# Adding a chain step's additive term inside TensorE's own bank, for both directions

## The chip, the cores and the metric

One Trainium2 chip, all 8 cores, one launch. Every core runs the same instructions on its own data: seven cores take a window of the latent sequence each, the eighth the prompt. The time is device microseconds of the slowest core; what is compared is the time of the whole kernel before and after the change.

## The reference

One step of a two-layer diffusion backbone: RMSNorm with adaLN, a mixer, a gated feed-forward network with a short convolution, twice. The mixer of layer 0 is a bidirectional gated DeltaNet beside a short gated convolution. Its chunked recurrence is what the change touches; per head and chunk of 64 tokens:

```
def step(s, inp):
    qg_i, kg_i, u_i, w_i, attn_i, gl_i = inp
    v_new = u_i - jnp.einsum("bhcd,bhde->bhce", w_i, s)
    o_i = (jnp.einsum("bhcd,bhde->bhce", qg_i, s)
           + jnp.einsum("bhcs,bhse->bhce", attn_i, v_new))
    s = s * gl_i[..., None, None] + jnp.einsum("bhcd,bhce->bhde", kg_i, v_new)
    return s, o_i
```

Written for the state alone, a chunk maps s to A s + B, with A = gl I - kg^T w and B = kg^T u. It runs from the first chunk on for one direction and from the last chunk back for the other.

## The kernel before

A core computes the outputs of its own 128 tokens (tile 0). The other 384 tokens of its window (three tiles, six chunks, NPOS = 6) serve only to bring the two states to its own tile: a chain of six steps for each direction c, on [128, 4 heads, 128] in float32. Direction 0 takes the chunks as pos = 0 to 5, direction 1 as pos = 5 to 0. A chunk counts in one direction only; a mask of 0 or 1 (`chain_mask`) says whether the state moves there or passes as it is.

Each engine has its program written out by hand, with semaphores between them. PSUM has 8 banks; `plan_banks` hands them out in turn (six of them in this stretch), `begin` waits until the last reader of a bank has let go, `filled` and `emptied` name the semaphores of a bank's writer and reader.

The stretch around the change, in the order of each engine's program:
- TensorE: the products u and w of the three tiles (`uw`, L700); then for each tile two groups "A" (L709) and two groups "B" (`products`, L660), one for each chunk of the tile; then `row(0)` (L720), which needs the diagonal that GpSimd makes; then the chain, per step one group of four products for each direction (L660), with three products of the short convolution (L728) behind steps 0 and 1; then the products with the last states: kS, qS, vn, o, Sn.
- VectorE: blocks of the adaLN product (`ada`, L1245, paced by DMA); then per tile `amat` = gl I - A (eight instructions, L1478) and, for each of the two chunks and both directions, one masked copy into `bmat` (L1489): bmat = mask x B + bmat, where `bmat` already holds (1 - mask) x the start state. Then the chain: per step and direction one instruction (L1497), cur = mask x (A s) + bmat, and one adaLN block behind each step. Then the update of `vbo` (L1505).
- ScalarE: copies `uw` out of PSUM (L999), later the row (L1006).
- GpSimd: the gated keys `kgz` (L1185), six scaled start states for direction 1 (L1143; those for direction 0 were made earlier), the diagonal for `row(0)` (L1196), `vbo` (L1201), and `kgo` (L1206), which overwrites part of `uw` and so waits for the last B.
- SP's queue: the loads of the adaLN blocks, each as soon as VectorE has read the block four before; after the own tile's state is done, the feed-forward weights.

The code's feed-forward layers come behind all this and take the second half of the time.

Of the kernel before, what the change touches and what calls it, by code (L numbers as in the profile page):

```python
# [18 lines left out]
P = 128  # L19
D = 1024  # L20
KD = D // P
NH, DK = 4, 128
# [64 lines left out]
def plan_banks():  # L87

    used, uses = [0] * 8, {}
    turn, turns = 0, 8  # L90

    def add(name, bank=None):
        nonlocal turn
        if bank is None:
            bank, turn = turn, (turn + 1) % turns
        uses[name] = (bank, used[bank])
        used[bank] += 1

    for k in range(KD):
        add(("hT", k))  # L100
    for h in range(NH):
        add(("K", h))
    add("ba")
    for h in range(2):
        add(("V", h))
    for i in range(TILES):
        add(("kt", i))
    add(("V", 2))
    add("sums")
    for b in range(NBATCH):  # L110
        add(("R", b))
    add(("V", 3))
    for i in range(TILES):
        add(("kT", i))
    for i in range(TILES):
        add(("gram", i))
    add("q")
    for l in range(OWN_LEVELS):
        live = [b for b in range(NBATCH) if l < batch_levels(b)]
        for kind in ("z", "dx"):  # L120
            for b in live if l else ():
                add((kind, l, b))
        for b in live:
            if l < batch_levels(b) - 1:
                add(("t", l, b))
        for n in AFTER.get(l, ()):
            for m in [("vt", i) for i in range(TILES)] if n == "vt" else [n]:
                add(m)

    turn, turns = 0, 6  # L130
    for i in range(OTHERS):
        for j in range(2):
            add(("uw", i, j))
    for i in range(OTHERS):
        for j in range(2):
            add(("A", i, j))
        for a in range(2):
            add(("B", i, a))
    for i in range(2):
        add(("row", 0, i))  # L140
    for i in range(2):
        add(("wo", i), 6 + i)
    for j in range(NPOS):
        for c in range(2):
            add(("chain", c, j))
    for n in ("kS", "qS", "vn"):
        for d in range(2):
            add((n, d))
    add("o")
    for d in range(2):  # L150
        add(("Sn", d))
    add("oT")
    for l in range(2):
        for i in range(2):
            add(("fh", l, i), 6 + i)
        for i in range(2):
            add(("dn", l, i), 4 + i)
        for j in range(GROUPS):
            add(("gu", l, j), j % 2)
            if j >= 1:  # L160
                add(("gt", l, j - 1), 2 + (j - 1) % 2)
            if j in ROWS_AFTER[l]:
                for i in range(2):
                    add(("row", ROWS_AFTER[l][j], i), 6 + i)
        add(("gt", l, GROUPS - 1), 2 + (GROUPS - 1) % 2)
        if l == 0:
            for i in range(2):
                add(("mix", i), 6 + i)
            for i in range(2):
                add(("py", i), i)  # L170
    return uses
# [25 lines left out]
def build(nc, t):  # L197
    ctx = ExitStack()
    with ctx:
# [320 lines left out]
        def _(pe):  # L520
# [182 lines left out]
            for i in range(OTHERS):  # L703
                pe.wait_ge(s_kgz, 2 * i + 2)
                for j in range(2):
                    pe.wait_ge(*emptied(("uw", i, j)))
                    out = begin(("A", i, j))
                    for h in range(2):
                        last = nc.tensor.matmul(out[:, 256 * h:256 * (h + 1)], uw[:, i, 2 * j + h, 1],  # L709
                                                kgz[:, i, :, 2 * j + h], start=True, stop=True)  # L710
                    end(("A", i, j), last)
                for a in range(2):
                    products(("B", i, a), kgz[:, i, a], uw[:, i, :, 0])

            def row(r):

# [14 lines left out]
            pe.wait_ge(s_state, 16)  # L731
            pe.wait_ge(s_yb, 1)
            fill = [(i, k) for i in range(2) for k in range(4, KD)]
            for j in range(NPOS):
                for c in range(2):
                    pos = j if c == 0 else NPOS - 1 - j
                    pe.wait_ge(*emptied(("A", pos // 2, 1)))
                    if j:
                        pe.wait_ge(*emptied(("chain", c, j - 1)))
                    s_in = state[:, c] if j == 0 else cur[:, c, j % 2]  # L740
                    products(("chain", c, j), amat[:, pos // 2, :, pos % 2], s_in)
                for _ in range((2, 1)[j] if j < 2 else 0):
                    short_conv_out(*fill.pop(0))

# [377 lines left out]
        def _(pool):  # L1122
# [77 lines left out]
            for d in range(2):  # L1200
                nc.gpsimd.tensor_tensor(vbo[:, d], vtok[:, 0], along(beta5[:, d]), ALU.mult).then_inc(s_vbo, 1)  # L1201

            for i in range(OTHERS):
                pool.wait_ge(*filled(("B", i, 1)))
            for d in range(2):
                nc.gpsimd.tensor_tensor(kgo[:, d], ktok[:, 0], along(ekg[:, d]), ALU.mult).then_inc(s_kgo, 1)  # L1206

# [13 lines left out]
        def _(dve):  # L1221
# [250 lines left out]
            for i in range(OTHERS):  # L1472
                for j in range(2):
                    n = ("A", i, j)
                    p = ready(n).rearrange("p (h a e) -> p h a e", h=2, a=2)
                    for h in range(2):
                        for a in range(2):
                            last = V.scalar_tensor_tensor(out=amat[:, i, 2 * j + h, a], in0=ident,  # L1478
                                                          scalar=egl[:, i, a, 2 * j + h:2 * j + h + 1], in1=p[:, h, a],
                                                          op0=ALU.mult, op1=ALU.subtract)  # L1480
                    last.then_inc(read_sem(n), 1)
                for a in range(2):
                    n = ("B", i, a)
                    pos = 2 * i + a
                    p = heads(ready(n))
                    for c in range(2):
                        j = pos if c == 0 else NPOS - 1 - pos
                        dve.wait_ge(s_s0, NPOS * c + pos + 1)
                        last = V.scalar_tensor_tensor(out=bmat[c][:, pos], in0=p, scalar=chain_mask[:, 0, c, pos:pos + 1],  # L1489
                                                      in1=bmat[c][:, pos], op0=ALU.mult, op1=ALU.add)  # L1490
                    last.then_inc(read_sem(n), 1)
            for j in range(NPOS):
                for c in range(2):
                    n = ("chain", c, j)
                    pos = j if c == 0 else NPOS - 1 - j
                    dve.wait_ge(*emptied(("B", pos // 2, pos % 2)))
                    V.scalar_tensor_tensor(out=cur[:, c, (j + 1) % 2], in0=heads(ready(n)), scalar=chain_mask[:, 0, c, pos:pos + 1],  # L1497
                                           in1=bmat[c][:, pos], op0=ALU.mult, op1=ALU.add).then_inc(read_sem(n), 1)
                ada(ADA_CHAIN[j])
# [280 lines left out]
```

## Time and profile before

| what | us |
|---|---|
| three runs of the kernel | 593.33, 598.64, 598.93 |
| their median | 598.64 |
| profiled execution: span of its slowest core (core 1) | 612.0 |
| spans of the eight cores in it | 588.6 to 612.0 |
| TensorE, VectorE, ScalarE, GpSimd busy in that span | 523.7, 401.9, 232.1, 101.1 |

The runs are timed without a profile. For the profiled execution the span from the first to the last instruction is known, and no time beside it. A busy time is a sum over stages with different limits; the trace must say which engine a stage waits for.

### The profile page before, as it was taken

How to read it: one execution, taken by the hardware profiler on the slowest of the kernel's cores; microseconds unless marked ns; L12 is line 12 of the kernel's file. 1: busy time of each engine (PE TensorE's matmuls, PEld its weight loads, DVE VectorE, ACT ScalarE, POOL GpSimd, SP SyncE). 2: the span in 40 equal slices, each digit the busy share in tenths (PEclk: the TensorE clock that was granted, in tenths of full speed). 3: DMA queues.
4: the chain of work that ended last, by engine and by line, in shares of the span. 5: the costliest groups of instructions: out<-in, count | busy, mean ns of one | idle time of the engine just before them, and what ended most of it. 6: DMA issues, size and time to landing. Idle time of an engine off the chain costs nothing.

```text
span 612.0 us, 6678 instructions; the slowest of 8 cores (588.6 to 612.0 us)
## 1 busy us (share of the span) xinstructions
PE 523.7 (86%) x2350; PEld 384.0 (63%) x2350; DVE 401.9 (66%) x673; ACT 232.1 (38%) x376; POOL 101.1 (17%) x78
## 2 busy tenths in 40 slices
PE   0049999859999899997895699999985899999995
PEld 0044565439999898896682577675635677666661
DVE  0555498986968986969989657575347556456423
ACT  2522116042151423230034746555263654454412
POOL 0000004003333676357100100102100000100000
PEclk9989979777888888887999599999997788888887
DMA  8799998871899949765369999999994199798500
GB/s 241 253 285 292 343 289 274 260 232 51 267 272 287 284 135 324 233 204 164 94 194 299 328 301 345 334 320 321 296 289 160 60 302 303 238 303 276 168 0 34
DMA packets 28112, 147.69 MB, mean 241 GB/s; under 512 B 3120, under 2 KB 3120, under 8 KB 16816
## 3 DMA queue, kind: packets, MB, share of 16 engines
q1 hardware_dynamic: 28080, 147.27, 77.2%
q8 instruction: 19, 0.31, 0.2%
q14 instruction: 13, 0.11, 0.1%
HBM read 146.21 MB, written 1.05 MB: 241 GB/s over the span
## 4 chain that ended last, share of the span: by engine, by line
PE 54%; DVE 21%; DMA 15%; issue 6%; ACT 3%; SPq 1%; DVEq 0%; ACTq 0%
PE ps L819 14%; DMA ada_ring<-in_w_rows 10%; DVE junk L1245 8%; PE ps L793 7%; PE ps L795 7%; PE ps L794 7%; PE ps L660 6%; PE ps L543 3%; PE ps L587 3%; DMA cols<-in_cols 2%; PE ps L720 2%; DMA ring<-in_w_ffn 2%; PE ps L596 1%; DVE xsys L1369 1%; DVE amat L1478 1%
## 5 line engine op out<-in xcount | busy, mean ns | idle before, releaser
L1245 DVE SCALAR_TENSOR_TENSOR junk<-ada_ring,cond 128x1024 bf16<-128x1024 f32 x96 | 128.8, 1342 | 43.1 <-DMA ada_ring<-in_w_rows 32.2
L1559 DVE TENSOR_TENSOR w_lo<-ring,w_hi 128x2048 fp32r<-128x2048 f32 x44 | 98.9, 2288 | 24.8 <-ACT w_hi L1040 24.8
L819 PE MATMUL ps<-ring,hid 128*128 128x512 f32 x176 | 87.4, 646 | 0.0
L793 PE MATMUL ps<-w_hi,h_hi 128*128 128x512 f32 x176 | 81.3, 462 | 6.0 <-DVE h_lo L1577 6.0
L1040 ACT ACTIVATE w_hi<-ring 128x2048 fp32r<-128x2048 f32 x44 | 81.4, 1899 | 7.3 <-DVE junk L1245 5.1
L795 PE MATMUL ps<-w_hi,h_lo 128*128 128x512 f32 x176 | 73.7, 419 | 0.0
L794 PE MATMUL ps<-w_lo,h_hi 128*128 128x512 f32 x176 | 73.7, 419 | 0.0
L819 PEld LDWEIGHTS ps<-ring,hid 128*128 128x128 f32 x176 | 35.1, 206 | 40.0 <-issue 39.9
L1588 DVE SCALAR_TENSOR_TENSOR convd<-ps,cols,convd 128x127 f32<-128x127 f32 x44 | 13.3, 345 | 69.6 <-ACT convd L1092 69.6
L1161 POOL TENSOR_TENSOR gsys<-msys,lmask 128x512 f32<-128x512 f32 x32 | 38.7, 1231 | 89.3 <-PE ps L660 44.6
L793 PEld LDWEIGHTS ps<-w_hi,h_hi 128*128 128x128 f32 x176 | 36.6, 208 | 18.3 <-issue 10.7
L543 PE MATMUL ps<-const,xn 128*128 128x128 f32 x28 | 7.3, 384 | 43.9 <-ACT x_in L880 31.8
L1084 ACT ACTIVATE gusb<-ps 128x512 f32<-128x512 f32 x22 | 13.1, 596 | 81.4 <-PE ps L795 81.4
L794 PEld LDWEIGHTS ps<-w_lo,h_hi 128*128 128x128 f32 x176 | 36.7, 209 | 11.1 <-issue 4.1
L795 PEld LDWEIGHTS ps<-w_hi,h_lo 128*128 128x128 f32 x176 | 36.4, 207 | 7.9
L559 PE MATMUL ps<-hT,mix_ring 128*128 128x512 f32 x64 | 30.2, 635 | 6.8 <-ACTq L889 6.8
L587 PE MATMUL ps<-hT,mix_ring 128*128 128x128 f32 x256 | 34.8, 308 | 0.0
L587 PEld LDWEIGHTS ps<-hT,mix_ring 128*128 128x128 f32 x256 | 34.5, 223 | 0.0
L543 PEld LDWEIGHTS ps<-const,xn 128*128 128x128 f32 x28 | 5.2, 203 | 45.6 <-issue 31.8
L660 PE MATMUL ps<-gsys,tsys 128*128 128x128 f32 x216 | 30.1, 308 | 1.8 <-DVEq L1424 1.8
L577 PE MATMUL ps<-hT,mix_ring 128*128 128x512 f32 x64 | 30.7, 638 | 0.0
L660 PEld LDWEIGHTS ps<-gsys,tsys 128*128 128x128 f32 x216 | 29.4, 223 | 2.0 <-issue 2.0
(224 smaller groups left out, 753.6 us busy)
## 6 DMA issues: line engine op xcount, KB each, us to landing
ring<-in_w_ffn SPq DMA_DIRECT2D x67, 1024.0 KB, 9.0
ada_ring<-in_w_rows SPq DMA_DIRECT2D x96, 512.0 KB, 6.1
mix_ring<-in_w_mix SPq DMA_DIRECT2D x18, 1024.0 KB, 10.7
x_in<-in_x SPq DMA_DIRECT2D x1, 1536.0 KB, 11.6
pe_row<-in_pe_row SPq DMA_DIRECT2D x1, 1024.0 KB, 14.6
lmask<-in_lmask SPq DMA_DIRECT2D x1, 1024.0 KB, 9.8
const<-in_const SPq DMA_DIRECT2D x1, 640.0 KB, 19.1
cond<-in_cond SPq DMA_DIRECT2D x1, 512.0 KB, 3.7
```

The costliest lines, as they stand in the source:

```text
L543: last = nc.tensor.transpose(out[:, P * j:P * (j + 1)], b, ident)
L577: last = nc.tensor.matmul(out, w[k // 4][:, k % 4, P * h:P * (h + 1)], hT[:, k], start=k == 0, stop=k == KD - 1)
L587: last = nc.tensor.matmul(out[:, P * h:P * (h + 1)], w[k // 4][:, k % 4, P * h:P * (h + 1)], hT[:, k, 0:P], start=k == 0, stop=k == KD - 1)
L660: last = nc.tensor.matmul(out[:, P * h:P * (h + 1)], lhs[:, h], rhs[:, h], start=True, stop=True)
L793: nc.tensor.matmul(out, hi, w_high, start=first, stop=False)
L794: nc.tensor.matmul(out, hi, w_low, start=False, stop=False)
L795: return nc.tensor.matmul(out, lo, w_high, start=False, stop=stop)
L819: last = nc.tensor.matmul(out, hid[:, j % 3, f], w[:, f, 512 * i:512 * (i + 1)], start=j == 0 and f == 0, stop=j == GROUPS - 1 and f == 1)
L1040: nc.scalar.activation(w_hi[:, HI_ORDER[v % HI_SLOTS]], ring[:, i % FFN_SLOTS], ACT.Copy).then_inc(s_whi, 1)
L1161: nc.gpsimd.tensor_tensor(gsys[:, b], msys[:, b], every(lmask[:, mask_at(l, b)]), ALU.mult).then_inc(s_g, 1)
L1245: V.scalar_tensor_tensor(out=junk[:], in0=ada_ring[:, ada_n % ROW_SLOTS], scalar=1.0, in1=cond[:], op0=ALU.mult, op1=ALU.mult, accum_out=m ...
L1559: V.tensor_tensor(w_lo[:, i % FFN_SLOTS], ring[:, i % FFN_SLOTS], w_hi[:, HI_ORDER[v % HI_SLOTS]].bitcast(F32), ALU.subtract).then_inc(s_w ...
```

## The change

The six "B" groups and the twelve masked copies at L1489 go. Each chain step of each direction now computes B itself: four products (`chain_added`) start the step's bank, and the four products with the state (`chain_moved`) add to the same bank. VectorE's instruction at L1497 stays as it was, now with bmat = (1 - mask) x start state and the whole sum A s + B in the bank. `chain_added` of a step is issued behind both `chain_moved` of the step before; that of step 0 stands behind `row(0)`. GpSimd's `kgo` waits for the last chain products, since `uw` is now read until then.

```
 def plan_banks, after the names ("A", i, j):
-        for a in range(2):
-            add(("B", i, a))
 TensorE:
-                for a in range(2):
-                    products(("B", i, a), kgz[:, i, a], uw[:, i, :, 0])
...
+            def chain_added(c, j):
+                pos = j if c == 0 else NPOS - 1 - j
+                out = begin(("chain", c, j))
+                for h in range(NH):
+                    nc.tensor.matmul(out[:, P * h:P * (h + 1)], kgz[:, pos // 2, pos % 2, h], uw[:, pos // 2, h, 0],
+                                     start=h == 0, stop=False, skip_group_check=True)
+
+            def chain_moved(c, j):
+                pos = j if c == 0 else NPOS - 1 - j
+                pe.wait_ge(*emptied(("A", pos // 2, 1)))
+                if j:
+                    pe.wait_ge(*emptied(("chain", c, j - 1)))
+                s_in = state[:, c] if j == 0 else cur[:, c, j % 2]
+                out = bank_of(("chain", c, j))
+                for h in range(NH):
+                    last = nc.tensor.matmul(out[:, P * h:P * (h + 1)], amat[:, pos // 2, h, pos % 2], s_in[:, h],
+                                            start=False, stop=h == NH - 1, skip_group_check=True)
+                end(("chain", c, j), last)
+
+            for c in range(2):
+                chain_added(c, 0)
             for j in range(NPOS):
                 for c in range(2):
-                    pos = j if c == 0 else NPOS - 1 - j
-                    pe.wait_ge(*emptied(("A", pos // 2, 1)))
-                    if j:
-                        pe.wait_ge(*emptied(("chain", c, j - 1)))
-                    s_in = state[:, c] if j == 0 else cur[:, c, j % 2]
-                    products(("chain", c, j), amat[:, pos // 2, :, pos % 2], s_in)
+                    chain_moved(c, j)
+                if j + 1 < NPOS:
+                    for c in range(2):
+                        chain_added(c, j + 1)
                 for _ in range((2, 1)[j] if j < 2 else 0):
                     short_conv_out(*fill.pop(0))
 GpSimd, ahead of kgo:
-            for i in range(OTHERS):
-                pool.wait_ge(*filled(("B", i, 1)))
+            for c in range(2):
+                pool.wait_ge(*filled(("chain", c, NPOS - 1)))
 VectorE, in the loop over tiles, behind amat:
-                for a in range(2):
-                    n = ("B", i, a)
-                    pos = 2 * i + a
-                    p = heads(ready(n))
-                    for c in range(2):
-                        j = pos if c == 0 else NPOS - 1 - pos
-                        dve.wait_ge(s_s0, NPOS * c + pos + 1)
-                        last = V.scalar_tensor_tensor(out=bmat[c][:, pos], in0=p, scalar=chain_mask[:, 0, c, pos:pos + 1],
-                                                      in1=bmat[c][:, pos], op0=ALU.mult, op1=ALU.add)
-                    last.then_inc(read_sem(n), 1)
 VectorE, in the chain:
-                    dve.wait_ge(*emptied(("B", pos // 2, pos % 2)))
+                    dve.wait_ge(s_s0, NPOS * c + pos + 1)
```

## Rows read from the trace of the kernel before

**Rows 1.** Spans by core: us from first to last instruction, mean granted TensorE clock.

```profile
core 1: 612.0 us, clock 0.861
```

**Rows 2.** Chain of waits, core 1, 262 to 345 us: start, length, what.

```profile
308.45 5.62 PE ps L660 x48
```

**Rows 3.** VectorE in order of time, core 1: start, busy us, instruction, count.

```profile
274.57 1.87 DVE L1245 SCALAR_TENSOR_TENSOR junk<-ada_ring,cond 128x1024 bf16<-128x1024 f32 x1
...
281.21 2.14 DVE L1478 SCALAR_TENSOR_TENSOR amat<-const,gates,ps 128x128 f32<-128x128 f32 x8
283.27 0.74 DVE L1489 SCALAR_TENSOR_TENSOR bmat_f<-ps,cols,bmat_f 128x512 f32<-128x512 f32 x1
...
295.31 0.73 DVE L1497 SCALAR_TENSOR_TENSOR cur<-ps,cols,bmat_f 128x512 f32<-128x512 f32 x1
295.97 0.73 DVE L1497 SCALAR_TENSOR_TENSOR cur<-ps,cols,bmat_b 128x512 f32<-128x512 f32 x1
296.63 1.21 DVE L1245 SCALAR_TENSOR_TENSOR junk<-ada_ring,cond 128x1024 bf16<-128x1024 f32 x1
...
297.77 0.74 DVE L1497 SCALAR_TENSOR_TENSOR cur<-ps,cols,bmat_f 128x512 f32<-128x512 f32 x1
```

**Rows 4.** GpSimd in order of time, core 1, 255 to 345 us.

```profile
266.40 10.94 POOL L1185 TENSOR_TENSOR kgz<-ktok,gates 128x512 f32<-128x512 f32 x6 [6.93 <-PE ps L660]
277.32 5.95 POOL L1143 TENSOR_SCALAR bmat_b<-state,cols 128x512 f32<-128x512 f32 x6
283.25 1.89 POOL L1196 TENSOR_TENSOR diag<-const,mod 128x1024 f32<-128x1024 f32 x1
...
290.71 2.04 POOL L1206 TENSOR_TENSOR kgo<-ktok,gates 128x512 f32<-128x512 f32 x2 [3.58 <-PE ps L660]
```

**Rows 5.** TensorE in order of time, core 1; in brackets idle time before, and releaser.

```profile
282.37 3.78 PE L660 MATMUL ps<-uw,kgz 128*128 128x128 f32 x16 [3.48 <-DVE amat L1478]
285.95 2.80 PE L709 MATMUL ps<-kgz,uw 128*128 128x256 f32 x8
...
290.37 1.88 PE L720 MATMUL ps<-diag,const 128*128 128x512 f32 x4
292.09 1.95 PE L660 MATMUL ps<-state,amat 128*128 128x128 f32 x16
293.87 1.88 PE L728 MATMUL ps<-mix_ring,yT 128*128 128x512 f32 x4
...
308.45 2.05 PE L660 MATMUL ps<-cur,kT 128*128 128x128 f32 x16 [0.39 <-DVE cur L1497]
...
316.83 1.95 PE L660 MATMUL ps<-vnew,kgo 128*128 128x128 f32 x16
```

**Rows 6.** Costliest groups of instructions: busy us, mean ns of one, idle before.

```profile
L587 PE MATMUL ps<-hT,mix_ring 128*128 128x128 f32 x256 | 34.8, 308 | 0.0
...
L660 PE MATMUL ps<-gsys,tsys 128*128 128x128 f32 x216 | 30.1, 308 | 1.8 <-DVEq L1424 1.8
```

**Rows 7.** Busy time and count by stretch, core 1; third from the end granted clock.

```profile
279.00:282.00 3.00, 0.00 (x0) 0.00 (x0) 2.93 (x8) 0.00 (x0) 3.00 (x4) 0.70 0.94 265
```

**Rows 8.** TensorE in order of time, core 2.

```profile
283.39 3.72 PE L660 MATMUL ps<-uw,kgz 128*128 128x128 f32 x16 [5.71 <-DVE amat L1478]
286.95 1.89 PE L709 MATMUL ps<-kgz,uw 128*128 128x256 f32 x8
```

**Rows 9.** TensorE in order of time, core 3.

```profile
277.36 3.78 PE L660 MATMUL ps<-uw,kgz 128*128 128x128 f32 x16 [5.69 <-DVE amat L1478]
280.93 3.10 PE L709 MATMUL ps<-kgz,uw 128*128 128x256 f32 x8
```

**Rows 10.** Busy time by stretch, as rows 7, cores 5 and 6 in this order.

```profile
302.00:308.00 6.00, 5.46 (x38) 5.02 (x37) 5.54 (x10) 0.00 (x0) 0.00 (x0) 0.81 0.53 175
...
302.00:308.00 6.00, 5.26 (x46) 4.94 (x45) 6.00 (x10) 0.00 (x0) 0.00 (x0) 1.00 0.67 227
```

**Rows 11.** TensorE in order of time, core 5.

```profile
312.43 2.31 PE L660 MATMUL ps<-cur,qf 128*128 128x128 f32 x16
```

## The prediction

> **What bounds the kernel now.** I read the spans of the cores first, then the chain of waits between 262 and 345 us, then that stretch engine by engine in order of time, then the clock. The slowest core is core 1, with a span of 612.0 us [rows 1]; the median of the three runs is 598.64 us, 13.4 less. The trace gives no time of that execution beside its span. I work out a difference from core 1's rows and set it on the median; every core runs the same instructions here.
>
> In the chain of waits, everything from the start of amat until TensorE's products with the last state is VectorE's; only then does the chain cross over [rows 2]. VectorE in order of time shows why [rows 3]: it goes without a gap from amat (eight instructions in 283.27 - 281.21 = 2.06 us, 0.26 each) to the masked copies of L1489, and from those into the chain. An instruction of 0.74 us on 128x512 lets the next begin after 0.66 (295.31 to 295.97). A chain step is two of them and one adaLN block of 1.14 (296.63 to 297.77): 2.46 us, which is also the distance of the steps, 297.77 - 295.31. TensorE needs 1.79 us for a step's eight products (two groups of four; a float32 product stands as two records, so that eight are x16; 293.87 - 292.09 = 1.78 [rows 5]), and so has 0.67 us free in each.
>
> The end of the stretch that I follow is the start of the products with the last state (kS), 308.45 [rows 5]. Its start is the end of GpSimd's first diagonal, 283.25 + 1.89 = 285.14 [rows 4], because the change leaves TensorE waiting there, as follows. Between the two lie 23.3 us now.
>
> **The change, part by part.**
>
> *VectorE.* Twelve masked copies of L1489 go: 12 x 0.66 = 7.9 us, all of them on the path now. The 24 amat instructions end at 281.21 + 24 x 0.26 = 287.4, not 295.3. The twelve instructions of L1497 stay, in form and in count.
>
> *TensorE, products.* The six ("B") groups of four products are gone, and twelve groups of the same products come, since each direction now wants its own bank: 24 products more, 24 x 0.2235 = 5.4 us at the full clock (eight in 1.79). That a product adds to a bank costs nothing that I can see: products that add eight deep (L587) and products that stand alone (L660) have the same mean, 308 ns [rows 6].
>
> *Where they lie.* `chain_added` for step j+1 stands behind both `chain_moved` of step j, on an engine that works in order. So a step is now 16 products, 3.58 us, where VectorE wants 0.66 + 0.66 + 1.14 = 2.46. VectorE's work of a step lies wholly beside the added products: cur of one direction is ready 0.85 us after its product, and 1.79 us of added products plus the other direction's 0.9 lie between. So the bound of the chain goes over to TensorE, and nothing of a step's 3.58 is hidden.
>
> *The start.* TensorE's order is: three tiles of A, row(0), the added terms of step 0, step 0. The last A waits for the last kgz, 266.40 + 10.94 = 277.34 [rows 4], and takes some 2 us. Then row(0) waits for the diagonal, which ends at 285.14, behind six scaled states (5.95) on GpSimd. Before, this wait was hidden, as row(0) ran at 290.37 [rows 5]. So TensorE stands idle for about 5.7 us and then starts on the path.
>
> *The clock there.* On core 1 TensorE was idle from 279 to 282, and the granted clock fell in that stretch (0.70 on the mean, so partly at 0.50, the 1.2 GHz level) [rows 7]. The eight products at 282.37 took 3.58 us to the next group, twice the 1.79; the group of four at 285.95 lasted 2.80, and 1.89 on core 2 where the clock was full [rows 5, 8]. An extra of 0.91 is 1.82 us at half clock, so the low level lasted 3.58 + 1.82 = 5.4 us after work began. On core 2 the same sum gives 3.6 (its second group is whole) [rows 8], on core 3 3.57 + 2 x (3.10 - 1.89) = 6.0 [rows 9]. Both had idled 5.7 us, as long as is to come. Before, this lay under VectorE's copies; now it is on the path, and costs half of its length: 2.7 us (1.8 to 3.0).
>
> *The sum.* From row(0) to the end of direction 0's last product: row(0) 1.72 (290.37 to 292.09), added terms of step 0 1.79, five more groups of added terms 8.94, five and a half steps of moved products 9.83, three short-convolution products of 512 columns at half a row each 2.58; together 24.85 at full clock, plus 2.7 for the clock. Then VectorE's 0.74 and three hand-overs of about 0.1: 28.6 after the diagonal's end. That is 28.6 - 23.3 = +5.3 (4.4 to 5.6 by the clock's bounds).
>
> *What moves with it.* GpSimd's kgo (2.04 [rows 4]) now waits for the last chain products, and behind it are queued only the diagonals of later stages, which wait for the normed residual anyway. Sn wants kgo at 316.83, 8.4 us after kS began [rows 5], so 6 us of cover remain. But kgo now runs beside VectorE's last adaLN block, and such a block took 1.87 beside kgz, 1.21 alone [rows 3]. The update of vbo then starts 2.6 us after kS in place of 1.7 and its second half is done at 4.65, where the second vn wants it at 4.57: 0.1 us. I take 0.1, between 0 and the 0.66 of the whole block. SP's queue waits neither for B nor for the chain; its adaLN loads are paced by VectorE's blocks, which keep their distance to the last state, and its feed-forward loads wait for what follows the chain, so they move by the same amount. The banks turn on by fewer names: an A group no longer waits for a bank that amat reads (the wait that ended at 282.37 [rows 5]), the chain's groups take banks that amat, row_copy or the step three before has read, and amat is done at 287.4, before the added terms of step 1. VectorE's new wait in the chain, for the scaled states, is met at 283.25 at the latest [rows 4]. Its removed waits on B cost nothing now. After kS the rest is the old program, 5.4 us later: nothing downstream waits for anything that doesn't come out of the chain.
>
> Forecast: +5.4 us (4.4 to 6.2), 598.64 + 5.4 = **604.0 us**, +0.9%.
>
> **The rivals.**
>
> *The chain stays with VectorE and the copies are a pure saving.* -7.9 us, 590.7. It holds if TensorE could put the added products into its idle time. Against it: it has 0.67 us free in a step and needs 1.79; for it speaks only that the ends of matmuls in a trace are modelled. 0.06.
>
> *The clock does not fall in the wait for the diagonal.* Then the 2.7 go: +2.7, 601.3. Against it: on cores 1, 2 and 3 it fell [rows 7 to 9], at idle times of 3.5 to 5.7 us [rows 5, 8, 9]. For it: only that the wait may turn out shorter, if GpSimd is quicker beside amat than beside the copies. 0.12.
>
> *The denser products bring the lower granted clock of 0.81 into the chain of the core that ends last.* This is the side on which the change is plainly slower. On core 5 the chain ran at 0.81 already, on core 6 beside it at 1.00 [rows 10], and eight products lasted 2.31 against 1.95 [rows 5, 11], x 1.185; before, VectorE hid most of that. Now the 24.85 - 2.7 us of work behind the low level would take 26.2, in all 5.4 + 26.2 + 1.0 = 32.6 after the diagonal, +9.3 with the 0.1 left out: 607.9. It decides as soon as this level holds over more than about a seventh of the chain, as that adds the 0.6 us up to 1%. For it: a step without free time on TensorE, on all eight cores at once. Against it: core 6 kept 1.00, and so did core 1, whose products in the chain lasted 1.95 [rows 5]. 0.20. 
>
> **How the numbers follow.** Forecast 0.62, the rivals 0.06, 0.12 and 0.20. A measurement of this kernel tells a difference of about 1%, some 6 us, from none. The forecast lies just under that; its upper end and the scatter of runs put 0.18 of its 0.62 over it. Slower by over 1%: 0.18 + 0.20 = 0.38. Faster by over 1%: the first rival alone, and a little of it lost to scatter, 0.05. Within 1%: the rest, 0.57. The range begins at the lowest run plus the forecast's low end, 593.33 + 4.4 = 597.7, and ends at the third rival, 608. The forecast's own range is 603.0 to 604.8.
>
> **What would show it.** TensorE idle for about 5.7 us behind the last A and row(0) at the end of the diagonal; products there at twice their time for 3.6 to 6 us; then sixteen products every 3.6 us without idle time, and VectorE with about 1.1 us of idle time in each step, released by TensorE; amat done 6.2 us after it began; 28.6 us from the diagonal to kS; kgo beside kS with no wait at Sn. Wrong it would be if a step took near 2.5 us, if VectorE had no idle time in the chain, if row(0) didn't wait, or if the stages behind the chain changed in length by more than 1 us.

## The result, and the profile after

| | before | changed |
|---|---|---|
| median of 20 runs each, us | 598.35 | 602.77 |
| ratio (95% interval) | | 1.0088 [1.0054, 1.0123] |
| profiled execution: time, us | not given | 599.17 |
| profiled execution: spans of the cores, us | 588.6 to 612.0 | 590.8 to 596.8 |
| diagonal's end to kS, us | 23.31 to 23.32 on six cores, 24.72 and 25.43 on cores 5 and 4 | 27.55 to 28.82, mean 28.05 |
| kS to the products with vnew (o), us | 6.51 to 6.52 on six cores, 7.57 on cores 4 and 5 | 6.51 to 6.52 |
| o to the first feed-forward product, us | 27.4 to 29.1 | 27.0 to 29.2 |

The change costs 0.88%, that is 5.3 us (3.2 to 7.4). The medians lie 4.4 us apart, because they are of all 20 runs of each kernel, while the ratio leaves out the runs in a slower state that either kernel falls into at times. The stage that the prediction followed, from the end of GpSimd's first diagonal to kS, is 4.7 us longer (28.05 - 23.31, against the six cores of before whose chain ran at full clock), which lies inside that interval; the two stages behind it kept their length. All rows of after are from core 0, the slowest one there, where no other core is named.

The chain of waits in the changed kernel (start, length, what):

```profile
276.54 5.95 POOL bmat_b L1161 x6
282.49 1.87 POOL diag L1214
284.40 3.54 PE ps L716 x4
287.94 1.78 PE ps L736 x16
...
310.17 1.80 PE ps L748 x16
312.06 0.06 DVE cur L1505
```

Before, the pieces between amat and the last state were VectorE's, and TensorE came in at kS alone [rows 2]. Now GpSimd's scaled states and diagonal are on the chain, then row(0), and then TensorE without a break until the last state. TensorE in order of time, the stretch that answers to [rows 5]:

```profile
276.59 3.10 PE L707 MATMUL ps<-kgz,uw 128*128 128x256 f32 x8 [1.96 <-POOL kgz L1203]
284.40 3.54 PE L716 MATMUL ps<-diag,const 128*128 128x512 f32 x4 [4.71 <-POOL diag L1214]
287.78 1.95 PE L736 MATMUL ps<-uw,kgz 128*128 128x128 f32 x16
...
302.86 1.95 PE L748 MATMUL ps<-cur,amat 128*128 128x128 f32 x16
304.64 1.95 PE L736 MATMUL ps<-uw,kgz 128*128 128x128 f32 x16
306.43 1.95 PE L748 MATMUL ps<-cur,amat 128*128 128x128 f32 x16
...
311.98 2.05 PE L658 MATMUL ps<-cur,kT 128*128 128x128 f32 x16
...
318.49 2.02 PE L779 MATMUL ps<-vnew,attn 128*128 128x128 f32 x16
320.35 1.95 PE L658 MATMUL ps<-vnew,kgo 128*128 128x128 f32 x16
```

The reader is to see three things. Row(0) has 4.71 us of idle time before it, where it had none before. It holds TensorE from 284.40 to 287.78, 3.38 us, where it held it 1.72 before. And behind it no row has idle time in brackets: a step is 306.43 - 302.86 = 3.57 us, eight added products (L736) and eight moved ones (L748) of 1.79 each. Windows of 4 us over the same time (third number from the end: the granted clock):

```profile
276.00:280.00 4.00, 3.10 (x8) 2.03 (x8) 3.83 (x6) 0.00 (x0) 4.00 (x4) 0.67 0.70 248
280.00:284.00 4.00, 0.00 (x0) 0.00 (x0) 4.00 (x15) 0.00 (x0) 4.00 (x5) 0.50 0.61 240
284.00:288.00 4.00, 3.60 (x7) 1.74 (x7) 2.69 (x11) 0.62 (x2) 2.34 (x3) 0.55 0.00 0
288.00:292.00 4.00, 4.00 (x38) 4.00 (x37) 1.13 (x2) 0.58 (x1) 0.00 (x0) 1.00 0.00 0
```

The clock is at 0.50 (the 1.2 GHz level) while TensorE waits and nearly to the end of row(0), and at 1.00 (2.4 GHz) from the first added product on. On core 0 it had begun to fall around the last A already, which took 3.10 us. On cores 1, 6 and 7 the last A was still at full clock. TensorE in order of time, core 1 of the changed kernel:

```profile
272.48 1.99 PE L707 MATMUL ps<-kgz,uw 128*128 128x256 f32 x8 [1.97 <-POOL kgz L1203]
...
280.28 3.78 PE L716 MATMUL ps<-diag,const 128*128 128x512 f32 x4 [5.80 <-POOL diag L1214]
283.85 2.68 PE L736 MATMUL ps<-uw,kgz 128*128 128x128 f32 x16
```

There the idle time is 5.80 us, and the low level reaches past row(0): the first added products last 2.68 us and not 1.95. VectorE, which answers to [rows 3]:

```profile
280.42 6.28 DVE L1496 SCALAR_TENSOR_TENSOR amat<-const,gates,ps 128x128 f32<-128x128 f32 x24
290.73 0.75 DVE L1505 SCALAR_TENSOR_TENSOR cur<-ps,cols,bmat_f 128x512 f32<-128x512 f32 x1 [4.04 <-PE ps L748]
...
304.02 0.75 DVE L1505 SCALAR_TENSOR_TENSOR cur<-ps,cols,bmat_f 128x512 f32<-128x512 f32 x1 [0.79 <-PE ps L748]
304.92 0.75 DVE L1505 SCALAR_TENSOR_TENSOR cur<-ps,cols,bmat_b 128x512 f32<-128x512 f32 x1
305.58 1.22 DVE L1263 SCALAR_TENSOR_TENSOR junk<-ada_ring,cond 128x1024 bf16<-128x1024 f32 x1
...
312.73 1.50 DVE L1263 SCALAR_TENSOR_TENSOR junk<-ada_ring,cond 128x1024 bf16<-128x1024 f32 x1
...
314.16 2.15 DVE L1513 SCALAR_TENSOR_TENSOR vbo<-ps,gates,vbo 128x128 f32<-128x128 f32 x8
```

The masked copies are gone, amat is done 6.28 us after it began, and what VectorE gained it spends waiting: 4.04 us ahead of the first state and 0.79 us in each of the last three steps, both ended by TensorE's products. (The steps behind which TensorE has short-convolution products leave it more, 2.50 and 1.29 us ahead of the next one.)

### The profile page after: what moved, and what is told of

It reads as the page before. It is cut to its first block, busy times and chain, and to the rows that moved or that the text cites. A ratio compares the mean times of both kernels' runs of the same rounds, so it can differ in the third digit from the quotient of the medians.

```text
span 596.8 us, 6754 instructions; the slowest of 8 cores (590.8 to 596.8 us)
## 1 busy us (share of the span) xinstructions
PE 493.6 (83%) x2398; PEld 361.8 (61%) x2398; DVE 398.2 (67%) x661; ACT 231.8 (39%) x376; POOL 101.8 (17%) x78
## 4 chain that ended last, share of the span: by engine, by line
PE 50%; DVE 20%; DMA 17%; issue 5%; ACT 3%; POOL 3%; SPq 1%; DVEq 0%; ACTq 0%; POOLq 0%
DMA ada_ring<-in_w_rows 13%; PE ps L837 13%; DVE junk L1263 8%; PE ps L811 7%; PE ps L813 7%; PE ps L812 7%; PE ps L658 4%; PE ps L541 2%; DMA cols<-in_cols 2%; PE ps L716 2%; POOL kgz L1203 2%; PE ps L748 2%; PE ps L736 2%; DMA ring<-in_w_ffn 2%; PE ps L585 1%
## 5 line engine op out<-in xcount | busy, mean ns | idle before, releaser
L811 PE MATMUL ps<-w_hi,h_hi 128*128 128x512 f32 x176 | 77.0, 437 | 6.0 <-DVE h_lo L1585 6.0
L837 PE MATMUL ps<-ring,hid 128*128 128x512 f32 x176 | 78.8, 592 | 0.0
L813 PE MATMUL ps<-w_hi,h_lo 128*128 128x512 f32 x176 | 70.5, 400 | 0.0
L812 PE MATMUL ps<-w_lo,h_hi 128*128 128x512 f32 x176 | 70.3, 399 | 0.0
L837 PEld LDWEIGHTS ps<-ring,hid 128*128 128x128 f32 x176 | 32.3, 190 | 35.4 <-issue 35.3
L811 PEld LDWEIGHTS ps<-w_hi,h_hi 128*128 128x128 f32 x176 | 34.3, 195 | 17.8 <-issue 10.0
L812 PEld LDWEIGHTS ps<-w_lo,h_hi 128*128 128x128 f32 x176 | 34.4, 195 | 10.1 <-issue 3.4
L813 PEld LDWEIGHTS ps<-w_hi,h_lo 128*128 128x128 f32 x176 | 34.0, 193 | 7.6
L585 PE MATMUL ps<-hT,mix_ring 128*128 128x128 f32 x256 | 29.2, 275 | 0.0
L585 PEld LDWEIGHTS ps<-hT,mix_ring 128*128 128x128 f32 x256 | 28.9, 192 | 0.0
```

What stands on the lines that cost most here:

```text
L585: last = nc.tensor.matmul(out[:, P * h:P * (h + 1)], w[k // 4][:, k % 4, P * h:P * (h + 1)], hT[:, k, 0:P], start=k == 0, stop=k == KD - 1)
L811: nc.tensor.matmul(out, hi, w_high, start=first, stop=False)
L812: nc.tensor.matmul(out, hi, w_low, start=False, stop=False)
L813: return nc.tensor.matmul(out, lo, w_high, start=False, stop=stop)
L837: last = nc.tensor.matmul(out, hid[:, j % 3, f], w[:, f, 512 * i:512 * (i + 1)], start=j == 0 and f == 0, stop=j == GROUPS - 1 and f == 1)
```

## The experiments

Twelve runs, ten of them of altered kernels, were made on three chips, where the kernel before had medians of 617, 622 and 613.5 us; each ratio is to the kernel before on its own chip. Since the change lies wholly in one stage, the main reading is that stage (diagonal's end to kS, on all eight cores), and the time stands beside it. The theory: TensorE bounds a step through the number of products on it, row(0) waits openly, and the clock falls in that wait. The rivals: the copies were a pure saving that something else hides; the cost lies in the order or the hand-over of each step, not in the count of products; the clock costs nothing.

### The kernels beside each other again (e11_changed_again, e12_before_again)

No edit: the changed kernel and the kernel before under new names.

> The changed kernel, unaltered, on the chip of these runs: stage 27.6 to 28.8, ratio 1.008 (1.005 to 1.012).

> The kernel before against itself: stage 23.3 where the clock is full, 24.7 to 25.4 where it is 0.81; ratio 1.000. How far its ratio lies from 1 tells what a measured difference of 0.2 to 0.3% is worth here.

The changed kernel gave 1.0077 [1.0035, 1.0120] and a stage of 27.58 to 29.03 us: the result repeats. The kernel before gave 0.9974 [0.9922, 1.0026] against itself and a stage of 23.31 to 23.33 us on all eight cores. A difference of 0.3% in the time says nothing here, therefore, while the stage of the kernel before repeats to 0.02 us in the trace. The changed kernel's own stages spread over 1.3 to 1.5 us in either trace, and the clock behind the wait for the diagonal makes that spread, as shown below.

### Does the number of added products set the step? (e1_twice, e2_without, e5_one_direction)

e1_twice computes the added products twice into each bank (the second pass starts the bank anew):

```
-                for h in range(NH):
-                    nc.tensor.matmul(out[:, P * h:P * (h + 1)], kgz[...], uw[...], start=h == 0, stop=False, ...)
+                for _ in range(2):
+                    for h in range(NH):
+                        nc.tensor.matmul(out[:, P * h:P * (h + 1)], kgz[...], uw[...], start=h == 0, stop=False, ...)
```

> The changed kernel with every group of added products computed twice into its bank (the second time starts the bank anew, so the values stay). Stage = from the end of GpSimd's first diagonal to the start of kS: 23.3 us before the change, 27.6 to 28.8 with it. Theory (TensorE's products are the bound of the chain): 48 products more at 0.2235 us each, stage +10.7, so 38.3 to 39.5, a step of 24 products in 5.36 us, and the time some 15 us over the kernel before (ratio 1.025). Rival (a step is bound by VectorE and the hand-overs between the engines, TensorE has room in it): stage +0 to +5.

e2_without leaves the additive term out altogether, so that its states lack it:

```
-                out = begin(("chain", c, j))
-                for h in range(NH):
-                    nc.tensor.matmul(out[...], kgz[...], uw[...], start=h == 0, stop=False, ...)
+                begin(("chain", c, j))
...
-                                            start=False, stop=h == NH - 1, skip_group_check=True)
+                                            start=True, stop=True)
```

> The changed kernel without the additive term at all: neither the added products nor the masked copies of B, so the states lack B. Theory: the copies were worth less than their 7.9 us, because behind them stand the wait of row(0) for the diagonal, the low clock that follows it, and VectorE's own 2.46 us per step: stage 18.7 to 20.5 us in place of 23.3, the time 3 to 4.5 us under the kernel before (ratio 0.993). Rival (the copies were a pure saving, the added products alone cost it): stage 15.4, the time 7.9 us less (0.987).

e5_one_direction makes the change for direction 0 alone; direction 1 keeps its "B" groups, with six masked copies:

```
+                if c:
+                    products(("chain", c, j), amat[:, pos // 2, :, pos % 2], s_in)
+                    return
...
-                    for c in range(2):
-                        chain_added(c, j + 1)
+                    chain_added(0, j + 1)
```

> Only direction 0 gets its additive term in the bank; direction 1 keeps the B groups and its six masked copies. Theory (TensorE's order and products are the bound): a step is 12 products, 2.68 us, but all 24 products of B come back ahead of row(0) and the last of them wait for amat's reads at the low clock; the chain starts about 292 on the clock of core 1 of the kernel before; stage (diagonal's end to kS; 23.3 before, 27.6 to 28.8 with the change) 25.6, up to 26.2, so halfway. Rival (the cost is in the hand-over from one engine to the other within a bank, once per step, not in the number of products): stage as with the change, 27.6 or more.

TensorE in order of time, e1_twice, core 0:

```profile
305.70 1.95 PE L749 MATMUL ps<-cur,amat 128*128 128x128 f32 x16
307.48 3.74 PE L737 MATMUL ps<-uw,kgz 128*128 128x128 f32 x32
311.06 1.95 PE L749 MATMUL ps<-cur,amat 128*128 128x128 f32 x16
```

The same of e2_without:

```profile
284.74 3.78 PE L716 MATMUL ps<-diag,const 128*128 128x512 f32 x4 [5.80 <-POOL diag L1211]
...
299.70 2.02 PE L745 MATMUL ps<-cur,amat 128*128 128x128 f32 x16 [0.44 <-DVE cur L1502]
302.16 2.02 PE L745 MATMUL ps<-cur,amat 128*128 128x128 f32 x16 [0.44 <-DVE cur L1502]
```

And of e5_one_direction (L660 and L755 are the moved products of directions 1 and 0):

```profile
300.84 1.06 PE L755 MATMUL ps<-cur,amat 128*128 128x128 f32 x8
301.73 1.06 PE L660 MATMUL ps<-cur,amat 128*128 128x128 f32 x8
302.63 1.06 PE L740 MATMUL ps<-uw,kgz 128*128 128x128 f32 x8
303.52 1.06 PE L755 MATMUL ps<-cur,amat 128*128 128x128 f32 x8
```

The step is 5.36 us with 24 products (311.06 - 305.70), 3.57 with 16, 2.68 with 12 (303.52 - 300.84), and each time that is the count times 0.223. With 8 it is 2.46 us (302.16 - 299.70), more than 8 x 0.223, and idle time released by VectorE's cur is back: below eleven products (2.46 / 0.223) VectorE bounds the step, above it TensorE does. The stages were 38.23 to 39.79 us (e1), 24.60 to 26.58 (e5) and 19.71 to 20.82 (e2), the ratios 1.0273 [1.0237, 1.0309], 1.0052 [1.0032, 1.0072] and 0.9978 [0.9947, 1.0008]. A price for the order or the hand-over of a step would stand beside the products in it; between the rows of e1 and e5 there is no idle time, and the step is the count times 0.223 to within 0.01 us. (That the stage of e5 lies halfway doesn't tell the two apart, as one direction has half of the hand-overs too.)

e2 also settles the first rival. Even with the additive term for nothing, the stage shortens by 2.5 to 3.6 us and not by 7.9, because row(0) then stands openly behind the diagonal, with 5.80 us of idle time before it on core 0 and products at twice their time. The time followed only in part: it fell by 0.2% (0.5% at most), where 0.7% was expected. At the first feed-forward product the gain still stands (54.4 us behind the diagonal on the mean, 58.0 in e12); whether it is lost behind that or in the scatter is open.

### What do the wait and the clock cost? (e4_idle_filled, e3_fills_in_wait)

e4_idle_filled puts six products that nobody reads into the wait ahead of row(0):

```
+            idle = begin(("wo", 0))
+            for i in range(6):
+                nc.tensor.matmul(idle, kgz[:, 0, 0, 0], uw[:, 0, :, 0], start=True, stop=True)
```

> The changed kernel with six products of 512 columns, whose result nobody reads, in TensorE's wait for the diagonal; they end about 0.5 us before it. Only the clock differs. Theory (half of the time at the low level is lost on the path): granted clock 1.00 or 0.81 across the diagonal's end, row(0) in 1.7 to 2.1 us in place of 3.4 to 3.8, stage 1.7 to 2.7 us shorter, 25.4 to 26.4. Rival (row(0) is slow there for another reason, or the clock's loss is hidden): stage as before, 27.6 to 28.8.

e3_fills_in_wait moves the three short-convolution products from steps 0 and 1 to the place ahead of row(0):

```
-            row(0)
...
+            for _ in range(3):
+                short_conv_out(*fill.pop(0))
+            row(0)
...
-                for _ in range((2, 1)[j] if j < 2 else 0):
-                    short_conv_out(*fill.pop(0))
```

> The changed kernel with the three short-convolution products of steps 0 and 1 moved ahead of row(0), into TensorE's wait for the diagonal. Theory: 3 x 0.86 = 2.6 us leave a chain that TensorE bounds, and the wait shrinks from 5 to 6 us to about 3; if the clock falls in that too, the stage is 25.0 to 26.2, if it holds, 23.0 to 24.0. Rival (VectorE or hand-overs bound a step): steps 0 and 1 shrink by less than 1 us together, stage over 27.

TensorE in order of time, e4_idle_filled, core 0 (its clock was 1.00 in the chain on all cores):

```profile
274.44 5.31 PE L720 MATMUL ps<-uw,kgz 128*128 128x512 f32 x12
280.40 1.98 PE L716 MATMUL ps<-diag,const 128*128 128x512 f32 x4 [0.65 <-POOL diag L1218]
282.22 1.95 PE L740 MATMUL ps<-uw,kgz 128*128 128x128 f32 x16
```

The same of e3_fills_in_wait:

```profile
274.55 2.74 PE L722 MATMUL ps<-mix_ring,yT 128*128 128x512 f32 x6
280.52 1.98 PE L716 MATMUL ps<-diag,const 128*128 128x512 f32 x4 [3.23 <-POOL diag L1213]
```

With the wait filled, row(0) starts where it did, at the diagonal's end, but holds TensorE for 282.22 - 280.40 = 1.82 us and not 3.38. The stage is 26.07 us on five cores. On the other three the clock had fallen around the last A (2.92 to 3.41 us, against 1.99), the filler ended 0.9 us after the diagonal, and the stage is 26.83. Against 27.55 to 28.82 of the changed kernel, 26.07 makes the cost of the low clock 1.5 to 2.75 us, 2.0 on the mean. The time, 1.0079 [1.0049, 1.0109], does not separate that from the changed kernel's; the stage does.

e3 gave three courses in one run. On core 0 the clock held through 3.23 us of idle time. On cores 1, 3, 5 and 6 it had fallen around the last A already (2.83 to 3.61 us, against 1.99), the three products behind it took longer, only 1.53 or 1.54 us of idle time were left ahead of row(0), and the clock was back at 1.00 by then. On these five cores row(0) lasted 1.98 and the stage was 23.5 us. On cores 2, 4 and 7 the rows were those of core 0, with 3.23 us of idle time, but the clock fell in it: row(0) lasted 2.50 to 3.04, the added products behind it 2.60 to 3.13 against 1.95, and the stage was 25.15. With three products less in the chain (2.58 us) and row(0) at full clock, the stage is within 0.2 us of before; the time was 1.0014 [0.9990, 1.0039]. What decides between holding and falling at the same order of work wasn't settled.

### Does kgo's later wait cost anything? (e10_kgo_early)

```
-                pool.wait_ge(*filled(("chain", c, NPOS - 1)))
+                pool.wait_ge(*filled(("chain", c, 3)))
```

> The changed kernel, kgo waiting only for step 3 of the chain, so that it no longer runs beside the last adaLN block. Theory (the wait costs next to nothing): the block takes 1.2 us in place of 1.5, kS to o 6.5 us as it was, stage unchanged at 27.6 to 28.8, ratio to the kernel before 1.008 as with the change. Rival (kgo's new wait is part of the loss): kS to o over 0.5 us shorter.

The last adaLN block ahead of vbo took 1.22 us where it had taken 1.50, and still kS to o was 6.51 to 6.52 us and the stage 27.88 to 28.97. The later wait costs nothing in these stages. No ratio stands on record for this kernel, so only its trace is used.

### Is the gain elsewhere in the order? (e8_before_fills, e6_rearranged, e7_shared_middle, e9_shared_middle_2)

e8_before_fills is the kernel before with e3's move alone: the three short-convolution products stand between A and "B" of tile 1.

```
+                if i == 1:
+                    pe.wait_ge(s_yb, 1)
+                    for _ in range(3):
+                        short_conv_out(*fill.pop(0))
```

> The kernel before, with its three short-convolution products of the chain moved into TensorE's wait for a bank between the A and B groups. Theory: VectorE bounds that stretch, so 2.6 us less on TensorE in the chain change nothing: stage 23.3, ratio 1.000. Rival (TensorE bounded the chain before too): stage 20.7 to 22.

The stage was 23.27 to 23.28 us on five cores, as in the kernel before, since TensorE isn't what bounds it there. On cores 0, 3 and 7 it was 24.1 to 24.7. TensorE on core 0, and the window of that stretch, e8_before_fills:

```profile
290.52 5.44 PE L660 MATMUL ps<-cur,amat 128*128 128x128 f32 x32 [2.12 <-DVE cur L1498]
...
290.00:296.00 6.00, 5.44 (x32) 5.28 (x32) 5.30 (x9) 0.00 (x0) 0.00 (x0) 0.72 0.26 87
```

Behind 2.12 us of idle time the mean clock was 0.72: the products that were moved away had kept TensorE busy there. The time, 0.9970 [0.9951, 0.9989], misses the 1.000 that was expected, but lies little further from one than the kernel before lay from itself (0.9974).

e6_rearranged keeps the added products in the bank and empties the path of the rest: e3's move, the added terms of step 0 and step 0 ahead of row(0), and amat in the order of tiles 0, 2, 1, so that both directions can start early.

```
+    for c in range(2):
+        add(("chain", c, 0))
...
-            row(0)
-
...
+                if j == 0:
+                    row(0)
...
-            for i in range(OTHERS):
+            for i in (0, 2, 1):
```

> The changed kernel with TensorE's order rearranged: the three short-convolution products of the chain and the added products of step 0 go into the wait for the diagonal, row(0) goes behind step 0, step 0 takes the two banks that amat reads first, and VectorE makes amat of tile 0, then 2, then 1 (the chain's ends first). Theory: the first products with the state start about 284.3 on the clock of core 1 before, then 10 groups of moved and added products follow without idle time: stage 20.8 (20.6 to 21.5), 2.5 us under the kernel before (ratio 0.996). Rival (a step is bound by something else than TensorE's count of products): stage over 23.

TensorE in order of time, e6_rearranged, core 0:

```profile
279.06 2.19 PE L738 MATMUL ps<-uw,kgz 128*128 128x128 f32 x16 [0.42 <-DVE amat L1498]
281.10 2.23 PE L750 MATMUL ps<-state,amat 128*128 128x128 f32 x16
283.16 1.95 PE L738 MATMUL ps<-uw,kgz 128*128 128x128 f32 x16
284.95 1.88 PE L718 MATMUL ps<-diag,const 128*128 128x512 f32 x4
286.67 1.95 PE L750 MATMUL ps<-cur,amat 128*128 128x128 f32 x16
```

The wait for the diagonal is gone, as TensorE works on the chain meanwhile; the one wait left is for a bank, 0.42 us. The stage is 21.10 to 21.69 us, 2.2 under before on seven cores and 7 under the changed kernel. The time, 0.9978 [0.9954, 1.0002], is below the changed kernel's, by intervals that don't touch, and not separable from before.

e7_shared_middle goes on from e6: tile 1, which both directions reach in steps 2 and 3, gets its "B" groups back, with four masked copies in VectorE's idle time, and the adaLN blocks are dealt out anew.

```
-ADA_LATE, ADA_CHAIN, ADA_OWN = 12, (1, 1, 1, 1, 1, 1), 3
+ADA_LATE, ADA_CHAIN, ADA_OWN = 12, (0, 1, 1, 1, 0, 2), 3
...
+                if pos // 2 == 1:
+                    products(("chain", c, j), amat[:, 1, :, pos % 2], s_in)
+                    return
...
+                if j == 0:
+                    for a in range(2):
+                        products(("B", 1, a), kgz[:, 1, a], uw[:, 1, :, 0])
```

> The last arrangement, and B of the middle tile (steps 2 and 3 of both directions) is again computed once for both directions and copied under the mask by VectorE, in the place of its adaLN block of step 0; one adaLN block of step 0 goes behind the stage, that of step 4 to step 5. Theory: eight products less on TensorE (1.8 us), four copies (2.6 us) on VectorE where it waits for TensorE: stage 19.5 (19.3 to 21.0), some 3.8 us under the kernel before (ratio 0.994). Rival (VectorE is the bound again as soon as it has copies): stage as in the last arrangement or longer.

The stage fell to 19.86 to 20.54 us, but a wait came up behind it (TensorE, e7_shared_middle, core 0):

```profile
306.86 2.19 PE L662 MATMUL ps<-vbo,xsys 128*128 128x128 f32 x16 [1.49 <-DVE vbo L1536]
```

Two adaLN blocks stood ahead of vbo, 1.49 and 1.86 us long while kgo ran, and kS to o grew from 6.5 to 8.4 us. The time was 0.9997 [0.9978, 1.0017], where 0.994 was expected.

e9_shared_middle_2 mends that: kgo waits for step 3 as in e10, and of the two blocks one moves into the wait for ScalarE's root, while the other stays.

```
+ADA_LATE, ADA_CHAIN, ADA_OWN = 12, (0, 1, 1, 1, 0, 1), 3
...
-                pool.wait_ge(*filled(("chain", c, NPOS - 1)))
+                pool.wait_ge(*filled(("chain", c, 3)))
...
+            ada(1)
```

> The arrangement with a shared middle tile, mended behind the chain, where it lost 1.9 us to two adaLN blocks and kgo ahead of vbo: one of the two blocks goes into VectorE's wait for ScalarE's rsqrt, the last one behind the own tile, and kgo waits only for the last reader of the part of uw that it overwrites (step 3). Theory: stage to kS stays at 19.9 to 20.5, and from the diagonal's end to the product o 26.4 to 27.1 (29.8 before, 34.1 to 35.3 with the change, 28.3 to 28.9 in the version with the loss), the time 3.4 us under the kernel before (ratio 0.9945). Rival (the loss lies elsewhere, or the adaLN blocks only move it): to o 28 or more.

The diagonal to o took 26.38 to 27.06 us, as expected and 3 under before. The time, 0.9988 [0.9930, 1.0046], missed the 0.9945 that was expected, which its interval still holds. From o to the first feed-forward product the kernel took 28.2 to 32.2 us, 31.7 to 32.2 on cores 0, 2 and 5, where the kernel before in the same batch took 26.3 to 29.5. ScalarE in order of time, e9_shared_middle_2, core 0:

```profile
332.70 1.91 ACT L1068 ACTIVATE w_hi<-ring 128x2048 fp32r<-128x2048 f32 x1 [3.36 <-DMA ring<-in_w_ffn]
```

The split of the feed-forward weights waits there for their transfers. From the diagonal to the first feed-forward product 57.2 us are left on the mean, against 58.0 in e12: of the 3 us won, less than 1 arrives. Why the nine transfers took a median of 18.3 us there to land, and 14.8 in e12 on core 0, is open; no run tells it apart.

## Why the prediction was right or wrong

The forecast of +5.4 us and the time of 604.0 met 602.77 and +5.3 (3.2 to 7.4). The mechanism is the one that was forecast; that the two differences agree to 0.1 us is luck in part, since the stage itself, with +4.7 for +5.3 said, is further off, and the interval is 4 us wide. Step by step:

- **VectorE.** Right: the copies left with their 7.9 us, amat took 6.28 us (6.2 said), and nothing of the 7.9 reached the end of the stage.
- **TensorE bounds the step.** Right: 3.57 us (3.58 said), and e1, e5 and e2 show that it follows the number of products. A product that adds to a bank costs what one that stands alone does, 0.223 us. The idle time of VectorE per step was 0.79 us, not 1.1: I had left out that the two cur instructions lie further apart, as each waits for its own direction's products (304.92 - 304.02 = 0.90, not 0.66), and the read of the block's sum, 0.08.
- **Row(0) in the open.** Right: it starts with the diagonal's end on every core. The 5.7 us of idle time came on cores 1, 6 and 7 (5.80 each). On the other five it was 4.5 to 5.3: "the last A takes some 2 us" supposed the full clock, and there it took 2.50 to 3.26.
- **The clock.** This is the term that was mis-sized: the low level cost 1.5 to 2.75 us, 2.0 on the mean (e4 against the changed kernel), and I took 2.7 out of 1.8 to 3.0. In this trace the cores fall into two groups: 1, 6 and 7 paid 2.2 to 2.75 us (stages of 28.27 to 28.82 less 26.07), and the five whose last A was slow already paid 1.5 to 1.9 (27.55 to 27.93). On core 0 the level ended a little ahead of row(0)'s end, 3.2 us after work began, under the 3.6 to 6.0 read in [rows 5, 8, 9]; on core 1 it was 5.1. I hadn't looked at the clock ahead of the last A. That an earlier fall shortens the later one would be read from these eight cores, but the repeat (e11) contradicts it as a rule: the two cores with the slowest last A there, 5 and 6 with 3.59 and 3.68 us, have the longest stages, 29.03 and 28.97, and in e10 cores 0 and 3 (3.68 us each) have 28.95 and 28.97. On core 6 of e11 the clock was at 0.50 in the last A, at 1.00 from 280 to 282, while TensorE waited for the diagonal, and at 0.50 again from 284 to 288. The repeat's low clock cost 1.5 to 3.0 us, 2.3 on the mean, so that the term's size differs from trace to trace, and what sets it on a core stays open.
- **The sum.** With the clock held, e4 had 26.07 us against 24.85 + 1.0 = 25.85 in the sum; on core 0 of the changed kernel the part behind row(0) was 311.98 - 287.78 = 24.20, where the sum has 24.85 - 1.72 + 1.0 = 24.13. So +5.3 was said for the stage and +4.7 came: the clock's term gave 0.7 less, the rest 0.2 more.
- **kgo.** Right that it doesn't matter; the 0.1 us was none, and the block beside it took 1.50 us, not 1.87. I had taken the block's price beside kgz, of which six instructions of 1.82 stand in a row; kgo has two of about 1.02. These two and the block are worked off in turn: the block begins at 312.73 and lets the next instruction go at 314.16, 1.43 us later and not 1.14, and kgo, 2.04 us alone [rows 4], ends at 315.12, as the row below shows. The Trainium skill ("SBUF — State Buffer", Who interferes with whom) tells of an exclusive lock on the ports that the two engines share, over which a VectorE instruction with two SBUF inputs contends with a GpSimd instruction that reads SBUF. If each holds it for a whole instruction, the block would, by estimate, wait until 312.10 + 1.02 = 313.12 and let go at 313.12 + 1.14 = 314.26, and kgo would end at 314.26 + 1.02 = 315.28. The trace agrees within 0.2 us.

GpSimd in order of time, the changed kernel, core 0, which answers to [rows 4]:

```profile
282.46 1.89 POOL L1214 TENSOR_TENSOR diag<-const,mod 128x1024 f32<-128x1024 f32 x1
...
312.10 3.02 POOL L1224 TENSOR_TENSOR kgo<-ktok,gates 128x512 f32<-128x512 f32 x2 [25.76 <-PE ps L748]
```

- **Downstream.** Right: kS to o (on the six cores that ran at full clock before) and o to the first feed-forward product kept their lengths.

Of the rivals, the pure saving falls by e1 and e2. That the clock would not fall is refuted by the trace, but its price was right: +2.7 was said and e4 shows 26.07 - 23.31 = 2.76. The clock of 0.81 came on no core of the changed kernel's trace in the chain, in which every core had 1.00. The Trainium skill's peak-current limit ("TensorE: Matmul & The Clock Gate", Part 1: The HAM clock gate), weighed there, is not borne out by this stretch, in which TensorE was busy without a gap on all eight cores from 290 to 307 us of each core's span, at a granted clock of 1.00. In e5_one_direction two cores of eight (4 and 5) showed 0.81 to 0.83 late in the chain, so that the level stays a risk of some cores that no run here ties to this change.

## What to carry to other kernels

Before work moves from one engine to another, divide the step by each engine's own need: TensorE had 0.67 us free in a step of 2.46 and was given 1.79, so the 7.9 us that VectorE was rid of could not arrive. Look at what the removed work had covered as well: behind the copies lay a wait of TensorE for another engine and the low clock that followed it, worth 2.0 us of that stage (the whole time of e4 didn't show it). Where such a wait comes into the open, work that is ready should be put into it (e6 did that with the chain's own first step), and a gain in one stage is to be followed up to the next transfer that can take it back (e9).

## What the runs showed of the hardware

The granted clock fell after idle times that differed little from those through which it held: behind the same 1.96 or 1.97 us ahead of it, the last A of the changed kernel took 1.99 or 2.00 us on three cores and 2.50 to 3.26 on five. Core 0 of e3 kept 1.00 through 3.23 us and a whole row(0) of 1.98, while on cores 2, 4 and 7 of the same run the clock fell in the same 3.23, and core 0 of e8 had 0.72 on the mean behind 2.12. The length of one idle time alone didn't tell which it would be. 512-column products that nobody reads, put into a wait, kept the clock at 1.00 on the five cores of e4 where it hadn't fallen around the last A, and brought the stage to 26.07 us, 2.0 under the mean of the changed kernel; on the other three it was 26.83.
